# Sample-state update on GpSimd and the experts' token copy on ScalarE, in a one-layer hybrid decoder step

### Which function is being tuned?

```python
# S_t = diag(a_t) S_{t-1} + k_t v_t^T ;  o_t = S_t^T q_t
S_new = exp(log_a)[..., None] * S + k[..., None] * v[..., None, :]
# 8 samples x (4 heads 128x128 and 4 heads 64x128), in and out of HBM
```

```python
u = xblk @ w_up[e] + b_up[e]              # 1024 -> 2048
glu, lin = split(u); glu = min(glu, 7); lin = clip(lin, -7, 7)
act = glu * sigmoid(1.702 * glu) * (lin + 1)
y   = act @ w_down[e] + b_down[e]         # 1024 -> 1024
```

### What does the change do?

The fade and the update of a unit of sample states become three GpSimd instructions of 128x1024 (state times fade, values times keys, their sum) in place of 16 smaller ones on ScalarE and VectorE; a second pair of values is fetched only after the sum of the unit before, as the buffer is now worked on in place. The copy of an expert's tokens into `xe` becomes eight ScalarE instructions of 128x56, each with a bias column, ahead of the sigmoid; `XE` counts the eight signals. The waits of the sigmoid on `turned` go.

```diff
-XE = 1
+XE = 8
...
+            def fade(u):
+
+                pool.wait_ge(sem(f"state_in{u}"), 16 if u < 4 else 32)
+                od.did(g.tensor_tensor(Ssam[:, u], Ssam[:, u], wide(fT[:, u, TP:T]), ALU.mult))
...
             for grp, us_of in ((0, range(4)), (1, range(4, 6))):
+                pool.wait_ge(sem("f_ready"), grp + 1)
+                for u in us_of:
+                    fade(u)
                 pool.wait_ge(sem("aux_used"), AUX_END[("vt", grp)])
...
                 for u in us_of:
-                    pool.wait_ge(sem("Ssam_ready"), TS * u + TS)
+                    v = vbc[u % 2]
+                    pool.wait_ge(sem(f"vbc_in{u % 2}"), 32 * (u // 2 + 1))
+                    od.link(g.tensor_tensor(v, v, wide(kT[:, u, TP:T]), ALU.mult))
+                    od.link(g.tensor_tensor(Ssam[:, u], Ssam[:, u], v, ALU.add), sem("Ssam_ready"))
+                    for rows, dst in state_out(u):
+                        pool.dma_start(dst, Ssam[rows, u]).then_inc(sem("states_stored"), 16)
                     if u + 2 in us_of:
                         values(u + 2)
...
-                if task in FADE_AT:
-
-                    u = FADE_AT[task]
-                    act.wait_ge(sem(f"state_in{u}"), 16 if u < 4 else 32)
-                    od.settle()
-                    for b in range(TS):
-                        od.did(A(Ssam[:, u, b, :], Ssam[:, u, b, :], ACT.Copy, scale=fT[:, u, TP + b:TP + b + 1]), sem("faded"))
...
+            def take_tokens(n, par):
+                act.wait_ge(sem("turned"), n + 1)
+                for x in range(XE):
+                    act.activation(xe[:, par, x // 2, x % 2, TS:BLK], bank[:, 6, BLK * x + TS:BLK * x + BLK], ACT.Identity,
+                                   bias=sh2p[:, x:x + 1]).then_inc(sem("xe_ready"), 1)
+
...
             take_gathered(0)
+            act.wait_ge(sem("sh2p_sb"), 1)
+            take_tokens(0, 0)
...
                 take_up(n)
                 take_gathered(n + 1)
-                glu_sigmoid(n, n * 2, n + 2)
+                take_tokens(n + 1, (n0 + 1) % 2)
+                glu_sigmoid(n, n * 2)
...
-                if task in RENEW_AT:
-
-                    u = RENEW_AT[task]
-                    dve.wait_ge(sem(f"vbc_in{u % 2}"), 32 * (u // 2 + 1))
-                    dve.wait_ge(sem("faded"), TS * u + TS)
-                    for b in range(TS):
-                        od.did(STT(Ssam[:, u, b, :], vbc[u % 2][:, b, :], kT[:, u, TP + b:TP + b + 1], Ssam[:, u, b, :],
-                                   ALU.mult, ALU.add), sem("Ssam_ready"))
...
-            def take_tokens(n, par):
-
-                dve.wait_ge(sem("turned"), n + 1)
-                TT(xe[:, par].rearrange("p j h s -> p (j h) s")[:, :, TS:BLK],
-                   bank[:, 6, :].rearrange("p (x s) -> p x s", s=BLK)[:, :, TS:BLK],
-                   sh2p.unsqueeze(2).to_broadcast([P, 8, CAP]), ALU.add).then_inc(sem("xe_ready"), 1)
-
```

More of the change, by code:

```diff
@@ L103, in aux_units @@
     return {"bup": 1, "vt": 3, "kdt": 3, "state": 3, "sam": 1, "samt": 1, "out": 4}.get(task[0], 0)
-FADE_AT = {("proj", HI, 0): 0, ("proj", HI, 1): 1, ("proj", HI, 2): 2, ("proj", HI, 3): 3, ("proj", GV, 0): 4, ("proj", GV, 1): 5}
-RENEW_AT = {("lev", 0, 4): 0, ("lev", 0, 5): 1, ("lev", 0, 6): 2, ("lev", 0, 7): 3, ("lev", 1, 4): 4, ("lev", 1, 5): 5}
 AUX_BANK = [6, 7, 0]
@@ L560, in _, with wide @@
                     pool.dma_start(Ssam[rows, u], src).then_inc(sem(f"state_in{u}"), 16)
+            def wide(x):
+                return x.unsqueeze(2).to_broadcast([P, TS, P])
+            def fade(u):
+                pool.wait_ge(sem(f"state_in{u}"), 16 if u < 4 else 32)
+                od.did(g.tensor_tensor(Ssam[:, u], Ssam[:, u], wide(fT[:, u, TP:T]), ALU.mult))
             def values(u):
@@ L576, in _ @@
                 pool.wait_ge(sem("v_dram"), 16 * grp + 16)
+                od.settle()
                 for u in us_of[:2]:
@@ L579, in _ @@
                 for u in us_of:
-                    pool.wait_ge(sem("Ssam_ready"), TS * u + TS)
+                    v = vbc[u % 2]
[4 more added lines that the diff above has]
+                        pool.dma_start(dst, Ssam[rows, u]).then_inc(sem("states_stored"), 16)
                     if u + 2 in us_of:
                         values(u + 2)
-                    for rows, dst in state_out(u):
-                        pool.dma_start(dst, Ssam[rows, u]).then_inc(sem("states_stored"), 16)
             pool.wait_ge(sem("x1tok_sb"), 2)
@@ L769, in _ @@
                 if k == 0:
-                    act.wait_ge(sem("Ssam_ready"), NQ * TS)
+                    act.wait_ge(sem("Ssam_ready"), NQ)
                 od.did(A(h2T[:, k, 0:TP], xT[:, k, 0:TP], ACT.Copy, scale=scale2[:, k, 0:1]), sem("u_ready"))
@@ L808, in take_up, with glu_sigmoid @@
                 act.activation(us[:, 0:512], bank[:, 0, :], ACT.Copy).then_inc(sem("us_act"), 1)
-            def glu_sigmoid(n, count, turns):
+            def glu_sigmoid(n, count):
                 act.wait_ge(sem("glu_ready"), n + 1)
-                act.wait_ge(sem("turned"), turns)
                 act.activation(te, tg, ACT.Exp, scale=-ALPHA).then_inc(sem("glu_step"), 1)
@@ L846, in _ @@
             take_gathered(NE - 1)
-            glu_sigmoid(NE - 2, 2 * (NE - 2), NE)
+            take_tokens(NE - 1, (NE - 1) % 2)
+            glu_sigmoid(NE - 2, 2 * (NE - 2))
             take_gates(NE - 2)
@@ L850, in _ @@
             take_gates(NE - 1, gpickT_last)
-            glu_sigmoid(NE - 1, 2 * (NE - 1), NE)
+            glu_sigmoid(NE - 1, 2 * (NE - 1))
             act.wait_ge(sem("table_ready"), 1)
@@ L859, in _ @@
                         take_gathered(n)
+                        take_tokens(n, 0)
                         take_up(n)
                         take_gates(n)
-                        glu_sigmoid(n, j * 2 + 2 * NE, n + 1)
+                        glu_sigmoid(n, j * 2 + 2 * NE)
                         act.nop()
@@ L1096, in _ @@
                 elif kind == "sam":
-                    pe.wait_ge(sem("Ssam_ready"), NQ * TS)
+                    pe.wait_ge(sem("Ssam_ready"), NQ)
                     pe.wait_ge(sem("qz_ready"), 2)
@@ L1132, in spread_d @@
                     for g in range(2):
-                        dst = bank[64 * g:64 * g + 64, 1, x0:x0 + 8 * n].rearrange("p (q a h s) -> p a h q s", q=2, a=2, h=2)
+                        dst = bank[64 * g:64 * g + 64, 1, x0:x0 + XE * n].rearrange("p (q a h s) -> p a h q s", q=2, a=2, h=2)
                         last = mm(dst[:, odd], ident[:, odd:odd + P - 1:2], rhs(g).rearrange("p (h q) s -> p h q s", h=2),
@@ L1780, in _ @@
             od.did(v.tensor_copy(cnt[:, :], bank[:, 2, P + 3 * NE:P + 4 * NE]), sem("cnt_sb"))
-            dve.wait_ge(sem("turned"), 1)
-            TT(xe[:, 0].rearrange("p j h s -> p (j h) s")[:, :, TS:BLK],
-               bank[:, 6, :].rearrange("p (x s) -> p x s", s=BLK)[:, :, TS:BLK],
-               sh2p.unsqueeze(2).to_broadcast([P, 8, CAP]), ALU.add).then_inc(sem("xe_ready"), 1)
             dve.wait_ge(sem("logit_psum"), 2)
@@ L1845, in _, with glu @@
             chain_at = od.count[id(od.chain)]
-            def glu(n, bias, link, following=None):
+            def glu(n, bias, link):
                 dve.wait_ge(sem("u_psum"), n + 1)
@@ L1857, in glu @@
                 v.tensor_scalar(tg, tg, LIMIT, None, ALU.min).then_inc(sem("glu_ready"), 1)
-                if following is not None:
-                    take_tokens(*following)
                 link(with_bias(tl, 1))
@@ L1942, in _ @@
                 take_up(n)
-                glu(n, bias_at(n), linker(n * GLU_LINKS + base0), (n + 1, (n0 + 1) % 2))
+                glu(n, bias_at(n), linker(n * GLU_LINKS + base0))
                 if n0 > 0:
@@ L1956, in _ @@
             take_up(NE - 2)
-            glu(NE - 2, bias_at(NE - 2), linker(base0 + GLU_LINKS * (NE - 2)), (NE - 1, (NE - 1) % 2))
+            glu(NE - 2, bias_at(NE - 2), linker(base0 + GLU_LINKS * (NE - 2)))
             add_up(NE - 3)
@@ L1987, in _ @@
                         make_gates(e, j + (NE + 2))
-                        take_tokens(n, 0)
                         take_up(n)
```

### What does the profiler show before the change?

The page is one execution under the profiler, slowest core; times in us unless marked ns, Lnnn a source line. Parts: engine busy times, 40 slices in busy tenths (PEclk is TensorE's granted clock), DMA queues, the critical chain, the costliest instruction groups (busy, mean ns, idle before and its releaser), DMA issues.

```text
span 1188.8 us, 14144 instructions
## 1 busy us (share of the span) xinstructions
PE 1122.4 (94%) x5624; PEld 498.8 (42%) x5624; DVE 414.6 (35%) x832; ACT 189.1 (16%) x370; POOL 28.0 (2%) x57
## 2 busy tenths in 40 slices
PE   6999999989999999999999989999999999999995
PEld 3777677853333333333333333333333333333332
DVE  1235644243333333333333343333333333333325
ACT  2061222321111111111111111111111111111112
POOL 0201010000000000000000000000000000000001
PEclk9999999989999999999999999999999999999998
DMA  9988984659999999999999999999999999999994
GB/s 373 314 332 215 343 285 174 265 202 416 427 428 427 426 429 428 428 428 428 428 428 428 428 430 427 427 428 425 430 427 427 429 427 429 428 428 426 429 427 183
DMA packets 46954, 460.96 MB, mean 388 GB/s; under 512 B 6756, under 2 KB 7728, under 8 KB 19096
## 3 DMA queue, kind: packets, MB, share of 16 engines
q1 hardware_dynamic: 40640, 449.66, 90.5%
q0 software_dynamic: 2752, 9.47, 3.5%
q10 hardware_dynamic: 3512, 1.14, 0.4%
HBM read 455.60 MB, written 4.65 MB: 387 GB/s over the span
## 4 chain that ended last, share of the span: by engine, by line
PE 63%; DMA 27%; DVE 2%; issue 1%; ACT 1%; ACTq 0%; DVEq 0%; SPq 0%
DMA ring<-in_w_up 26%; PE bank L1264 24%; PE bank L1316 14%; PE bank L1303 5%; PE bank L971 4%; PE bank L1243 3%; PE bank L1192 2%; PE bank L1280 2%; DMA arena<-sample_values 1%; PE bank L1252 1%; PE bank L1045 1%; PE bank L912 1%; PE bank L1291 1%; PE bank L1028 1%; PE bank L1121 0%
## 5 line engine op out<-in xcount | busy, mean ns | idle before, releaser
L1264 PE MATMUL bank<-ring,arena 128*64 128x512 f32 x2048 | 456.3, 595 | 29.6 <-DMA ring<-in_w_up 27.6
L1264 PEld LDWEIGHTS bank<-ring,arena 128*64 128x64 f32 x2048 | 141.8, 137 | 335.6 <-issue 279.0
L1316 PE MATMUL bank<-ring,arena 128*64 128x512 f32 x1024 | 227.5, 596 | 1.0 <-DVE arena L1867 0.9
L1316 PEld LDWEIGHTS bank<-ring,arena 128*64 128x64 f32 x1024 | 70.5, 137 | 135.0 <-issue 131.5
L971 PE MATMUL bank<-arena,ring 128*128 128x264 f32 x448 | 104.4, 389 | 1.8 <-DVE arena L1509 1.8
L1843 DVE COPY arena<-bank 128x512 f32<-128x512 f32 x32 | 22.1, 692 | 210.8 <-PE bank L1264 210.8
L808 ACT ACTIVATE arena<-bank 128x512 f32<-128x512 f32 x32 | 19.1, 598 | 452.6 <-PE bank L1264 452.6
L971 PEld LDWEIGHTS bank<-arena,ring 128*128 128x128 f32 x448 | 83.4, 190 | 16.8 <-issue 3.0
L1899 DVE TENSOR_TENSOR arena<-bank,arena 128x512 f32<-128x512 f32 x32 | 22.1, 691 | 186.2 <-PE bank L1316 186.2
L1303 PE MATMUL bank<-arena 64*128 64x512 f32 x256 | 80.6, 627 | 0.8 <-issue 0.8
L1894 DVE TENSOR_TENSOR arena<-arena,bank 128x512 f32<-128x512 f32 x128 | 79.2, 680 | 4.3 <-PE bank L1303 4.3
(11 more groups left out here) (307 smaller groups left out, 678.4 us busy)
## 6 DMA issues: line engine op xcount, KB each, us to landing
ring<-in_w_up SPq DMA_DIRECT2D x128, 2048.0 KB, 31.7
ring<-in_w_down SPq DMA_DIRECT2D x63, 2048.0 KB, 30.7
ring<-in_w_ada SPq DMA_DIRECT2D x24, 1024.0 KB, 13.1
ring<-in_w_in SPq DMA_DIRECT2D x14, 1024.0 KB, 14.6
ring<-in_w_o SPq DMA_DIRECT2D x4, 1024.0 KB, 9.6
ring<-in_state_hgrn POOLq DMA_DIRECT2D x4, 512.0 KB, 10.6
arena<-sample_values POOLq DMA_DIRECT2D x4, 512.0 KB, 13.6
out_hgs<-ring POOLq DMA_DIRECT2D x4, 512.0 KB, 13.4
```

Of the source, the lines that this page charges most:

```text
L1264: last = mm(bank[64 * half:64 * half + 64, b, :], xe[:, par, k % 4, k // 4, :], pairs[:, slot, col:col + 512], start=(k == 0), stop=(k == ...
L1316: last = mm(bank[64 * half:64 * half + 64, b, :], actT[:, k, :], pairs[:, slot, D * kk + 512 * half:D * kk + 512 * half + 512], start=(k = ...
```

### How long did it take before?

| what | value |
| --- | --- |
| time, median of 3 runs | 1190.6 us (1190.01 to 1190.71) |
| time of the profiled execution | 1190.6 us |
| span of the profiled execution | 1188.8 us |
| TensorE busy | 1122.4 us (94%) |
| VectorE busy | 414.6 us (35%) |
| ScalarE busy | 189.1 us (16%) |
| GpSimd busy | 28.0 us (2%) |
| bytes read from HBM | 455.6 MB, 387 GB/s over the span with the writes |
| chain that ended last | TensorE 63%, DMA 27%, VectorE 2% |

### What happened to the run time?

Change in run time: +0.76%.

The changed kernel took 1200.81 us (median of 9; 1194.28 to 1206.34) against 1190.71 us (median of 9; 1189.91 to 1197.35): a ratio of 1.0076, 95% interval 1.0049 to 1.0101. It is slower, by 5.8 to 12.0 us, and its nine times spread over 12.1 us, those of the kernel before over 7.4 us. The profiled execution took 1203.21 us, 12.6 us more than that of before.

What follows compares the result with a forecast made beforehand. The prediction took expert weight loading to bound the kernel from the first expert on. Its terms, 1.4 + 0.6 - 1.4 = +0.6 us, plus 0.4 us for slowed VectorE operations, gave 1191.6 us, range 1189.3 to 1196 us.

Steps and rivals of the forecast that it cites:

- the price of VectorE held up by GpSimd: VectorE operations slowed while GpSimd runs beside them: 0.4 us added to the sum.
- strongest way to slower: GpSimd and two-input VectorE operations block each other; level steps held up to 2.5 us, three or four places: 1196 us; slower 0.33.
- Freeing VectorE gives back only 1.38 us: Ahead of the experts, taking sample states off VectorE and ScalarE removes only one TensorE wait on VectorE, 1.38 us.
- GpSimd's own work, 46 us, is done before the states are read: Ahead of the sample matmuls: 18 GpSimd operations of about 2.5 us end near 175 us; states are read at 187 us.
- The token copy costs 2.0 us in its first two experts and nothing after: Start of expert loop: the ScalarE copy loses 1.4 us at the first refill, about 0.6 us in expert 1; later losses hidden.
- Delays in the expert loop are hidden behind the loads: Expert loop: up matmuls wait 27.6 us in total for weight loads, so TensorE delays are absorbed, save at the loop's start.

### Why was the prediction wrong?

The prediction was 1191.6 us, 1.0 us (0.08%) more than before and called no change, within 1189.3 to 1196.0 us; measured were 1200.81 us, slower by 0.49 to 1.01%.

**The main cause.** GpSimd's 128x1024 instructions keep out VectorE's instructions that read two operands from the large on-chip memory (SBUF), and ahead of the experts TensorE waits for those with hardly any slack. With the state update alone moved to GpSimd the kernel took 1200.17 us (ratio 1.0077, 1.0045 to 1.0109), as slow as with the whole change; with the whole change and each GpSimd instruction cut in eight pieces of 128x128 it took 1193.23 us, the time before (ratio 1.0005, 0.9992 to 1.0018; the kernel before took 1193.18 us in that series). In the trace, six VectorE instructions behind which TensorE waits went from 1.65 to 7.97 us, and another from 0.43 to 4.73 us. Two predicated copies that take their data from PSUM ran beside a GpSimd instruction unslowed (1.31 us together, 1.30 us before).

The Trainium skill, page "SBUF — State Buffer", section "Who interferes with whom", says that a VectorE instruction with two SBUF inputs contends with a GpSimd instruction that reads SBUF, over a shared port pair that is an exclusive lock, while one with at most one SBUF input (outside the two-port modes) does not. The trace agrees with the kinds of instruction, by the 4.73 us and the 1.31 us above. It shows more than one instruction of waiting, though: with the fades (state times fade, one GpSimd instruction for each unit of states) moved to about 97 us, a single VectorE instruction took 6.90 us instead of 0.69 us, through more than one fade of about 2 us.

**The step that failed: the price of VectorE held up by GpSimd.** The sum gave it 0.4 us. In the profiled execution it was 11.9 us, taken from how much later the same TensorE instructions start than before: 5.8 us where VectorE's first level steps meet four fades near 74 us (from 1.35 to 7.18 us), 5.5 us at a second such meeting near 150 us (from 5.73 to 11.28 us), 0.5 us at smaller ones before the sample matmuls. Each includes what the lower clock behind the wait cost. The prediction had this as its strongest way to slower, with waits of at most 2.5 us at three or four places and 1196 us. The mechanism was right, its weight and size were not. Two things were left out. Dependent VectorE instructions pay again and again: six in a row lost 6.3 us, not 2.5 us. And TensorE's clock fell behind its wait: after 2.45 us of waiting, the next matmuls took 3.68 and 5.45 us instead of 2.00 and 3.78 us, 3.35 us on top of the wait, with a granted clock of 0.63 between 86 and 92 us where it was 1.00 before. That is the lower of the two levels, 1.2 GHz, for most of the stretch. The profile before held the warning: TensorE nearly always busy ahead of the experts, so with no slack, and fades that, at the first meeting, can start only when the forget gates are ready, which is the very moment at which VectorE begins the level steps. The second pair of fades started when GpSimd had finished the sums before it.

**Freeing VectorE gives back only 1.38 us.** Right in the profiled executions: that wait is gone in the changed kernel, and the lateness falls there from 7.18 to 5.73 us. In others it may give more. With the token copy alone changed, and so with the sample states still on VectorE and ScalarE, the same wait was 2.04 us, and the lower clock behind it cost 1.7 us more.

**GpSimd's own work, 46 us, is done before the states are read.** Right in the outcome, a little high in size: its eighteen instructions were busy for 37.9 us (14.3 + 11.9 + 11.7), the last ended at 185 us, later than the 175 us counted. The first values were fetched from 100.15 us instead of 92.97 us; the rest of the delay wasn't taken apart. The states were ready in time all the same: the sample matmuls at 199 us waited 0.46 us for another VectorE instruction, as before.

**The token copy costs 2.0 us in its first two experts and nothing after.** Right in kind, roughly in size. The eight ScalarE instructions took 1.69 us, not 2.0; with them the gap ahead of the first up matmuls grew from 0.77 to 1.89 us, so these came 1.12 us later, and the fifth load into a used weight slot another 0.49 us. From there to the end nothing was added (5.69 us late at that load, 5.7 us at the end, with the copy alone changed). With the copy alone changed the kernel was 3.3 us slower (1.8 to 5.0 us). In its profile the matmuls behind the longer gap also took 8.75 us instead of 7.09 us, at the lower clock in part; with the GpSimd work cut in eight, the gap was the same 1.89 us and they took 7.09 us. So the fall of the clock there comes in some executions and not in others, and how much of the 3.3 us it makes on average stays open. Open too is why the kernel with the copy and the cut GpSimd work shows none of the 3.3 us: its interval of 1.0 us faster to 2.2 us slower has room for the copy less what freeing VectorE gives back, no more.

**Delays in the expert loop are hidden behind the loads.** Right: the up matmuls' wait for weights shrank from 27.6 to 16.0 us, while the loads ran at 428 GB/s in both, and of 12.6 us of difference 12.1 us were there when the fifth load into a used weight slot was issued.

The prediction took both parts' costs from a single profile. In the profile of the full change 1.35 us come from projection weights that landed late, and the loss at the second meeting (5.5 us) was 1.9 us in the profile with the state update alone moved, where the same VectorE instruction took 0.84 us instead of 4.73 us. The profile before has a fall of the clock near 250 us that the one after lacks, which hides 2.8 us of the loss. The 11.9 us are thus of one execution; what the runs bear out on the median is 5.8 to 12.0 us for the whole change.

### What carries over to other kernels?

Work moved to an idle GpSimd is free only if VectorE isn't on the path to the bounding engine while it runs: look for VectorE instructions with two SBUF operands in that stretch, above all chains of dependent ones, and count each as waiting for at least a whole GpSimd instruction. If the work must go there, try it in small pieces; here cutting 128x1024 into 128x128 cost GpSimd about 5 us more in the first fades (13.21 instead of 8.19 us) and took the kernel from a ratio of 1.0076 to one of 1.0005. And price a wait of TensorE of 2 us or so by what follows it as well, since here, behind a wait of 2.45 us, the lower clock cost 3.35 us.

### What was not expected of the hardware?

- A VectorE instruction can be kept out by several GpSimd instructions in a row: 6.90 us behind fades of 128x1024, and 4.18 and 3.92 us behind at least eight pieces of 128x128 each time. In other places VectorE came in between (2.27 us for six instructions beside the same stream of pieces). What decides it wasn't tried.
- What a wait of TensorE cost at the lower clock behind it didn't follow its length: 2.45 us of waiting were followed by 3.35 us lost, 5.29 us by 1.25 us, 1.41 us by 1.6 us, and 1.89 us by 1.5 us in one execution and by nothing in another.
- GpSimd's products and sums took 1.94 and 2.38 us for 128x1024, less than twice its 1.27 us for 128x512.
